# Norms of a two-decoder kernel on VectorE alone, memory chunks between a norm and the next stage, mixer chunks in another order

## What was changed

1. **Norm by token tile, on VectorE.** `norm` handles tile 0 wholly, then tile 1: two adds and statistics by halves, then (x - mean) * gain over 1024 columns, then * rstd + bias in two halves, with gain and bias from row tables. It writes `res` itself; GpSimd only computes `rstd` and loads the tables. Transposes read `res`, with a wait per half tile.
2. **Splitting from PSUM.** ScalarE copies PSUM rounded straight to `xh` (`widen`), VectorE subtracts PSUM - `xh` to `xl` (`narrow`): `xf` and the separate rounding copy go.
3. **`finish`.** The last two accumulating chunks are worked together, tile 0 in both, then tile 1. In an FFN the last hidden split is thus wanted after half a chunk.
4. **Fillers.** At five boundaries of the first decoder a key or value chunk of the memory stands between the last accumulation and the transposes. It uses one of the four banks that the boundary leaves free (`first_bank`: accumulation in banks 4 to 7, after the mixer 0 to 3). These chunks leave the mixer, which keeps k1 k2 k3 v0 in layer 0 and k3 v0 v1 in layer 1. Layer 1 after the mixer and after cross attention, and the boundary into the second decoder, have no filler. Where a filler stood, the next chunk is `feature_tiles_late`: the passes with `whi` first, the pass with `wlo` last, in two banks.
5. **Mixer.** The order is rf0 rf1 rq0 rq1 cc ch cb pu ri0 ri1 rg0 rg1, then the memory's. Levels begin with the fifth chunk (position 4) instead of the sixth. GpSimd does the convolution in pieces after the spreads 4 to 7, the first windows after spread 7, the rest after spread 8. The reciprocal is in two halves at positions 13 and 14. `w_out` is taken in the order o0 o3 o1 o2, the last two by `finish`.
6. **Second decoder.** `rms` works by halves, squares scaled by 1/32 before the sum; the gain comes from a row table on VectorE (`scaled`). `out` is stored in quarters.
7. **Start.** `mem` is transposed after the first gate and up chunk of the first FFN, not before them.
8. **All loops are unrolled,** both decoders' chunks are one stream with static addresses; `plan` lists it.

```diff
+MIX = ["rf0", "rf1", "rq0", "rq1", "cc", "ch", "cb", "pu", "ri0", "ri1", "rg0", "rg1"]
+TAIL = [["k1", "k2", "k3", "v0"], ["k3", "v0", "v1"]]
+FILL = {(0, 0): [(0, "k0")], (0, 1): [(0, "v1")], (0, 2): [(1, "k0")], (0, 3): [(1, "k1")], (1, 0): [(1, "k2")]}
...
-            for ring, name in ((A, "stream_a"), (B, "stream_b")):
-                stream, count = dram[name], ring.chunks
-                with sp.Fori(0, DEPTH) as l:
+            for c in range(len(PLAN)):
+                s = c % SLOTS
+                if c >= SLOTS:
+                    sp.wait_ge(split_ready[s], uses_to(c) - 1)
+                sp.dma_start(raw[:, s, :], dram["stream"][c * P:(c + 1) * P, :]).then_inc(raw_full[s], 16)
...
+            def feature_tiles_late(c, bank, ah, al, arrives):
+                wh, wl = parts(c, KT)
+                pe.wait_ge(hi_ready[c % SLOTS], uses_to(c))
+                for ft in range(2):
...
+                        nc.tensor.matmul(out, wh[:, k, cols], ah[:, k, :], start=(k == 0), stop=False)
+                        nc.tensor.matmul(out, wh[:, k, cols], al[:, k, :], start=False, stop=False)
+                chunk_in(c)
+                for ft in range(2):
+                    for k in range(KT):
+                        last = nc.tensor.matmul(ps[:, bank + ft, 0:TOK], wl[:, k, ft * P:(ft + 1) * P], ah[:, k, :],
+                                                start=False, stop=(k == KT - 1))
...
+            def finish(bank0, before, final, split=None):
+                for t in range(TT):
+                    rows = slice(t * P, (t + 1) * P)
+                    c, ah, al = before
+                    if t == 0:
+                        chunk_in(c)
...
+                    c, ah, al = final
+                    if t == 0:
+                        if split is not None:
+                            pe.wait_ge(split[0].sem, split[1])
+                        chunk_in(c)
...
+            def fillers(l, j):
+                for n, (layer, name) in enumerate(fill(l, j)):
+                    pe.wait_ge(added.sem, 4 * (4 * l + j) + n + 1)
+                    if name[0] == "k":
+                        feature_tiles(A(layer, name), first_bank(j) + n, mh, ml)
+                    else:
+                        token_tiles(A(layer, name), first_bank(j) + n, mh, ml)
...
+            def widen(r, bank0):
+                for b in range(4):
+                    act.wait_ge(turned.sem, 4 * r + b + 1)
+                    nc.scalar.activation(xh[:, 2 * b:2 * b + 2, :], bank_pairs(bank0 + b), ACT.Copy).then_inc(x_hi.sem, 1)
+            def boundary(l, j, c):
+                high(c + 2)
+                high(c + 3)
+                widen(4 * l + j + 1, 4 - first_bank(j))
+                for n, (layer, name) in enumerate(fill(l, j)):
+                    evict(layer, name, memory_home(name), bank_pairs(first_bank(j) + n))
...
+            def narrow(r, bank0):
+                for b in range(4):
+                    tiles = slice(2 * b, 2 * b + 2)
+                    dve.wait_ge(x_hi.sem, 4 * r + b + 1)
+                    nc.vector.tensor_tensor(xl[:, tiles, :], bank_pairs(bank0 + b), xh[:, tiles, :].bitcast(F32), ALU.subtract)\
+                        .then_inc(x_ready.sem, 1)
...
+                        nc.vector.scalar_tensor_tensor(ybuf[:, t, cols], res[:, t, cols], ALPHA, ps[:, bank0 + 2 * t + half, :],
+                                                       ALU.mult, ALU.add).then_inc(added.sem, 1)
...
+                    order.put(nc.vector.scalar_tensor_tensor(ybuf[:, t, :], ybuf[:, t, :], mv[:, t, 0:1], tabg,
+                                                             ALU.subtract, ALU.mult))
+                    order.settle()
+                    dve.wait_ge(rstd_ready.sem, 2 * q + t + 1)
+                    for half in range(2):
+                        cols = half_cols(half)
+                        nc.vector.scalar_tensor_tensor(res[:, t, cols], ybuf[:, t, cols], rstd[:, t:t + 1], tabb[:, cols],
+                                                       ALU.mult, ALU.add).then_inc(normed.sem, 1)
...
+            def boundary(l, j, c):
+                norm(l, j, c)
+                narrow(4 * l + j + 1, 4 - first_bank(j))
+                low(c + 2)
...
+                    if n in (13, 14):
+                        cols = half_cols(n - 13)
+                        order.put(nc.vector.reciprocal(RG[:, cols], RG[:, cols]))
...
+                for n in range(1, 9):
+                    spread(l, n)
+                    if n == 4:
+                        conv_product(l)
+                    if n == 5:
+                        conv_lag(l, 1)
+                    if n == 6:
+                        conv_lag(l, 2)
+                    if n == 7:
+                        conv_gate(l)
+                        narrow_windows(l)
+                wide_windows(l)
```

More of the change, by code:

```diff
@@ L488, in accumulate @@
                             for half in range(2):
-                                last = nc.tensor.matmul(
-                                    ps[:, 4 + 2 * t + half, :], a[:, k, rows], w[:, k, half * 512:(half + 1) * 512],
-                                    start=(first and k == 0 and n == 0), stop=False)
-                last.then_inc(chunk_done[s].sem, 1)
-            def turn(src, bank0, done=turned):
-                for t in range(TT):
-                    yield t
+                                last = nc.tensor.matmul(ps[:, bank0 + 2 * t + half, :], a[:, k, rows], w[:, k, half_cols(half)],
+                                                        start=(first and k == 0 and n == 0), stop=False)
@@ new lines, in mixer @@
+                for n, name, c in chunks:
+                    b = mixer_bank(l, n)
+                    if n >= 4 or n == 3 and fill(l, 0):
+                        pe.wait_ge(evacuated.sem, EVICTED[l, chunks[max(n - 4, 0)][1]])
+                    if n == 0 and fill(l, 0):
+                        feature_tiles_late(c, 0, xh, xl, 4 * l + 1)
+                    elif name in ("ri0", "ri1"):
+                        token_tiles(c, b, xh, xl)
+                    elif name[0] == "v":
+                        token_tiles(c, b, mh, ml)
+                    elif name[0] == "k":
+                        feature_tiles(c, b, mh, ml)
+                    else:
+                        feature_tiles(c, b, xh, xl, 4 * l + 1 if n == 0 else None)
+                    if 4 <= n <= 12:
+                        level(l, n - 4)
+                    if n == len(chunks) - 2:
@@ L1027, in _ @@
[L1027 to L1032 removed]
+                    nc.scalar.activation(yh[:, 2 * b:2 * b + 2, :], bank_pairs(b), ACT.Copy).then_inc(attn_hi.sem, 1)
+                high(A(l, "co3") + 1)
+            widen(0, 0)
+            high(1)
+            for l in range(DEPTH):
+                ffn(l, 0)
+                boundary(l, 0, A(l, "fd10"))
@@ L1052, in rms_widen @@
[L1052 to L1058 removed]
+                boundary(l, 2, A(l, "co3"))
@@ new lines, in _ @@
+            order.put(nc.vector.memset(eps[:], RMS_EPS))
+            order.settle()
+            narrow(0, 0)
+            low(1)
+            for l in range(DEPTH):
+                ffn(l, 0)
+                boundary(l, 0, A(l, "fd10"))
+                mixer(l)
+                boundary(l, 1, A(l, "o2"))
+                cross_attention(l)
+                boundary(l, 2, A(l, "co3"))
+                ffn(l, 1)
+                if l == 0:
+                    boundary(l, 3, A(l, "sd10"))
+            norm(1, 3, A(1, "sd10"))
```

1631 lines of the change are left out of this document (762 added, 869 removed).

## The program it belongs to

```python
# first decoder, each layer; ALPHA = 4 ** 0.25
h = layer_norm(ALPHA * h + 0.5 * swiglu(h, gate, up, down), g0, b0)       # FFN, D_FF = 2816
z = h @ w_in   # split into cb, cc, ch (256 each), rq, rf, ri, rg (512 each), pu (256)
mix = concat([short_gated_conv(ch, cb, cc), hgrn2(rq, rf, ri, rg), multiscale_pool(pu)]) @ w_out
h = layer_norm(ALPHA * h + mix, g1, b1)
h = layer_norm(ALPHA * h + cross_attn(h, mem, wq, wk, wv, wo), g2, b2)    # mem: 256 x 1024
h = layer_norm(ALPHA * h + 0.5 * swiglu(h, gate, up, down), g3, b3)
# second decoder, each layer
x = x + merged_attention(rms_norm(x, attn_norm)) @ w_out    # three attentions, 12 gate chunks
x = x + (silu(conv(u_gate)) * conv(u_val)) @ w_down         # u = rms_norm(x, mlp_norm) @ w_up
```

## The kernel as it stood

| | |
|---|---|
| median of three runs | 2265.1 us (2264.05 to 2268.37) |
| profiled execution, span | 2263.6 us |
| TensorE busy | 2106.8 us, 93% |
| VectorE busy | 1312.3 us, 58% |
| ScalarE busy | 1014.3 us, 45% |
| GpSimd busy | 287.5 us, 13% |
| moved from HBM | 348.24 MB, 154 GB/s |

### Profiler output for the unedited kernel

How to read it: one execution, slowest core, us unless ns; L and a number is a source line. 1 busy time by engine, 2 the same in 40 slices (tenths; PEclk the granted TensorE clock), 3 DMA queues, 4 the chain that set the end, 5 groups by cost and what they waited for, 6 DMA issues and landing times.

```text
span 2263.6 us, 36286 instructions
## 1 busy us (share of the span) xinstructions
PE 2106.8 (93%) x14608; PEld 1958.4 (87%) x14608; DVE 1312.3 (58%) x1273; ACT 1014.3 (45%) x1138; POOL 287.5 (13%) x201
## 2 busy tenths in 40 slices
PE   8997997979998997997979987999999989999999
PEld 7997996979988997996879977988899989888998
DVE  5446576464456446567464465445776644457665
ACT  4433534434334343544433435536455464454553
POOL 0002263020001002272020020300000003010000
PEclk9998998989998998998989998979999999899999
DMA  7553434345535553443345524413455444133553
GB/s 275 186 185 130 168 131 149 119 146 188 186 143 190 187 183 130 168 143 137 131 144 187 181 90 173 172 58 112 149 186 185 170 150 149 56 124 138 201 179 122
DMA packets 50574, 351.05 MB, mean 155 GB/s; under 512 B 5680, under 2 KB 6320, under 8 KB 9488
## 3 DMA queue, kind: packets, MB, share of 16 engines
q1 hardware_dynamic: 46928, 338.79, 42.4%
q0 software_dynamic: 2944, 10.18, 1.3%
q10 hardware_dynamic: 576, 0.35, 0.1%
HBM read 348.24 MB, written 1.05 MB: 154 GB/s over the span
## 4 chain that ended last, share of the span: by engine, by line
PE 64%; issue 27%; DVE 6%; POOL 1%; ACT 1%; DMA 0%; DVEq 0%; ACTq 0%; POOLq 0%; SPq 0%
PE ps L489 15%; PE ps L450 14%; PE ps L451 13%; PE ps L452 13%; DVE wlo L1217 1%; PE ps L465 1%; PE ps L466 1%; PE ps L464 1%; PE ps L480 1%; DVE xh L1252 1%; DVE xl L1254 1%; PE ps L559 1%; PE ps L636 1%; PE ps L656 1%; POOL rstd L1720 1%
## 5 line engine op out<-in xcount | busy, mean ns | idle before, releaser
L1217 DVE TENSOR_TENSOR wlo<-raw,whi 128x2048 fp32r<-128x2048 f32 x322 | 756.8, 2352 | 569.5 <-ACT whi L862 568.4
L450 PE MATMUL ps<-xh,whi 128*128 128x256 f32 x3168 | 918.9, 290 | 62.1 <-DVE xl L1254 53.4
L451 PE MATMUL ps<-xl,whi 128*128 128x256 f32 x3168 | 908.7, 287 | 0.0
L452 PE MATMUL ps<-xh,wlo 128*128 128x256 f32 x3168 | 908.0, 287 | 0.0
L862 ACT ACTIVATE whi<-raw 128x2048 fp32r<-128x2048 f32 x322 | 615.7, 1913 | 354.7 <-PE ps L489 195.2
L450 PEld LDWEIGHTS ps<-xh,whi 128*128 128x128 f32 x3168 | 622.1, 196 | 72.7 <-DVE xl L1254 56.2
L451 PEld LDWEIGHTS ps<-xl,whi 128*128 128x128 f32 x3168 | 621.5, 196 | 4.5 <-issue 2.4
L452 PEld LDWEIGHTS ps<-xh,wlo 128*128 128x128 f32 x3168 | 620.5, 196 | 0.0
L489 PE MATMUL ps<-whi,yh 128*128 128x512 f32 x576 | 179.0, 392 | 0.0
L489 PE MATMUL ps<-wlo,yh 128*128 128x512 f32 x576 | 177.9, 390 | 0.0
L489 PE MATMUL ps<-whi,yl 128*128 128x512 f32 x576 | 177.6, 389 | 0.0
(11 more groups left out here) (273 smaller groups left out, 2516.5 us busy)
## 6 DMA issues: line engine op xcount, KB each, us to landing
raw<-in_stream_a SPq DMA_DIRECT2D x196, 1024.0 KB, 4.7
raw<-in_stream_b SPq DMA_DIRECT2D x124, 1024.0 KB, 4.7
work<-in_ln_g POOLq DMA_DIRECT2D x8, 512.0 KB, 4.2
work<-in_ln_b POOLq DMA_DIRECT2D x8, 512.0 KB, 5.1
res<-in_x SPq DMA_DIRECT2D x1, 1024.0 KB, 5.4
work<-in_mem POOLq DMA_DIRECT2D x1, 1024.0 KB, 12.0
out<-res SPq DMA_DIRECT2D x2, 512.0 KB, 2.6
work<-in_con_b SPq DMA_DIRECT2D x1, 896.0 KB, 4.4
```

Of the source, the lines that this page charges most:

```text
L450: nc.tensor.matmul(out, wh[:, k, cols], ah[:, k, :], start=(k == 0), stop=False)
L451: nc.tensor.matmul(out, wh[:, k, cols], al[:, k, :], start=False, stop=False)
L452: last = nc.tensor.matmul(out, wl[:, k, cols], ah[:, k, :], start=False, stop=(k == KT - 1))
L1217: nc.vector.tensor_tensor(wlo[:, s, :], raw[:, s, :], whi[:, s, :].bitcast(F32), ALU.subtract)\
```

## A guess before measuring

TensorE, 93% busy, was taken to lose its winnable time waiting at stage boundaries. Terms -67.4 - 17 - 17 - 3 + 3.8 + 0.4 + 6 = -94.2 gave span 2169.4, predicted median 2171 us, range 2154 to 2196.

## Timing with the edit

New time over old: 0.9547, so faster.

The changed kernel takes 2163.0 us (median of four runs, 2162.31 to 2163.75), against 2265.2 us before: a ratio of 0.9547, 95% interval 0.9533 to 0.9560. 2171 was forecast, and the range was 2154 to 2196.

What follows compares the result with a forecast made beforehand.

Steps and rivals of the forecast that it cites:

- Filled boundaries: Five first-decoder boundaries with a filler: cost about 4.6 us each, 23 in place of 90.4 in all, so -67.4 us.
- Late pass: First chunk behind a filler, at the filled boundaries: 0.3 us of each boundary's cost for the late `wlo`.
- Unfilled boundaries and into the second decoder: Two layer 1 boundaries without filler: 9.9 us each, -17 in all; into the second decoder: 15 against 32.1, -17.
- The second decoder's FFN: Convolutional FFNs: TensorE stalls 2.6 us for the late hidden split; layer 0 counted 0, layer 1 +3.8 us.
- the boundary gain: Second decoder's own three boundaries: first matmul about 1.8 us sooner at two, -3 us; layer 0's gain eaten by the stall.
- The start: Kernel start: first matmul 1.8 to 2.9 us earlier, memory's 16 transposes of 3.3 us moved: +0.4, bounds -1 to +3.
- Unrolling: Unrolled loops and static addresses throughout: 0 us, bounds -1 to +5.
- Mixer: First decoder's two mixers: loss per layer from 5.1 to 8.2 us, late at level 3; +6 for both, bounds -4 and +24.
- The first (GpSimd's pieces make the levels late): Rival: GpSimd's convolution between spreads makes the mixer's levels the bound, 8 to 12 us more per mixer, 2192; chance 0.17.
- The second (the clock falls at filled boundaries): Rival: transposes don't keep the clock up at filled boundaries, 5 times 1.5 to 3 us, 2182; chance 0.13.
- The third: Rival: the mixer is no worse than before and the chains are as short as counted, 2161 us; chance 0.12.
- The fourth and fifth: Rivals: fillers run after the chain, 2200 us, chance 0.03; convolution and windows enter both mixers' level chain, 2267, chance 0.02.

## Review

### Why the prediction was right, and where its terms were off

**Filled boundaries**, -74.3 for -67.4. The mechanism is as told: the chain on VectorE ends at T+7.4 (forecast T+7.0 to 7.5), 1.6 us behind the filler's end, while the transposes run. TensorE and VectorE at the first, where T is 205.34:

```profile
211.09 2.36 PE L523 MATMUL ps<-con,res 128*128 128x128 f32 x16
```

```profile
211.33 1.41 DVE L1316 SCALAR_TENSOR_TENSOR res<-work,rstd 128x512 f32<-128x512 f32 x2 [0.53 <-POOL rstd L1687]
213.24 2.48 DVE L1231 TENSOR_TENSOR xl<-ps,xh 128x512 fp32r<-128x512 f32 x4 [0.50 <-ACT xh L907]
```

The term that was off is the transposes. I took 3.31 us for 16 from the start of the kernel and called it the price at the full clock; behind a filler 16 take 1.9, or 2.4 with a short wait. Those at the start did not run at the full clock, though the view prints 1.00 there (the last section has the rows). With a gap of 0.6 to 0.9 and a first chunk of 6.1 us with its late pass the boundary comes to 3.1 to 3.3 us. (The terms of the forecast add up to 4.5, not 4.6; and a mean granted clock of 0.64 over an old boundary is 72% of it at 1.2 GHz, not half.)

**Late pass.** Its cost was put at 0.3 us, and the first chunk takes 0.4 more; its worth was not counted. It is worth 5.7 us at each filled boundary.

**Unfilled boundaries and into the second decoder**, first matmul at T+7.5, T+7.8 and T+12.5, forecast T+7.6 twice and T+11.5. From the first matmul on the clock took 1.0 and 2.0 us at the two unfilled ones, forecast 2.3 each, and 0.6 into the second decoder, forecast 3.5. There the chain was 1.0 us longer than I had put and the clock 2.9 cheaper, and the second is luck: in the other kernels with the same instructions these three boundaries cost 8.3 to 9.6, 8.3 to 9.8 and 12.5 to 14.5 us.

**The second decoder's FFN.** The stall was forecast at 2.6 us in both layers and measured 2.35, but in layer 0 I left out the slow clock behind it (1.7), and the boundary gain was put at 1.8 us where 4.5 came. The run with the old form in layer 0 shows that stall and head start cancel there. That the forecast of 0 for the two together came out (-0.3) is luck: the loss was 1.6 us larger than put, and the gain 2.7. The two boundaries behind an attention gained 2.0 and 2.4 us, forecast 1.8 each and 1.5 in the sum. The last of them cost 8.7 us before, not the 8.4 of the prediction, whose stretch ended two matmuls early.

**The start.** Forecast +0.4, measured +0.5, but not for the reasons given. The first matmul comes 1.5 us earlier, not 1.8 to 2.9, since it now waits 4.99 us for the first weight split; the memory's transposes take 1.7 us, not 3.3; and the first two chunks take 1.8 us longer than two at the full clock, which the sum did not have. A wait of 1.09 us in the kernel before is gone.

**Unrolling.** Forecast 0: the FFNs of the first decoder take 181.0 us between their boundaries before and 181.0 to 181.1 after.

**Mixer.** Both halves of the sum held. The work alone takes 129.0 us in layer 0 (the kernel with the copy early and the pieces later), so the kernel before lost 134.15 - 129.0 = 5.2 us (forecast 5.1) and the changed one 7.9 (forecast 8.2): a gap of 6.4 and 1.5 of clock. The 8.2 is not what its own terms give: 4.5 and twice 1.08 (1.77 for 0.69) make 6.7, not 7.1, and with the clock's 1.6 and the 0.4 they come to 8.7. The cause was named too broadly, too. I blamed the round of splits, exponentials and products; the copy's input had been ready for 13 us and it stood behind them on ScalarE. When it moved, the levels kept pace but for 1.8 us.

**Rivals.** The first (GpSimd's pieces make the levels late) is worth 1.5 us of gap at level 3 and 0.8 to 1.0 of each mixer's time, not 8 to 12. The second (the clock falls at filled boundaries) fell: PEclk is 1.00 there, though TensorE does nothing but transposes for 1.9 to 2.4 us and then idles 0.6 to 0.9. The third named nearly the measured time, 2161, but on the ground that the mixers are no worse: they are, by 6.1 us. The fourth and fifth fell by the waits of the result.

**Not in the sum:** the attention of the second decoder's layer 0, 4.1 us longer with the same matmuls.

```profile
1381.93:1614.93 233.00, 229.13 (x1594) 204.72 (x1592) 118.69 (x140) 121.78 (x180) 28.95 (x12) 0.94 0.36 131
1826.82:2064.13 237.31, 233.44 (x1594) 208.50 (x1592) 119.31 (x140) 122.10 (x180) 28.95 (x12) 0.92 0.37 129
```

```profile
1276.76:1513.82 237.06, 233.16 (x1594) 208.15 (x1593) 120.15 (x141) 123.21 (x184) 29.51 (x13) 0.92 0.35 128
```

The first two lines are the kernel before, layers 0 and 1, the third the changed kernel's layer 0. TensorE's idle time is the same, 3.9 us; the granted clock is not. Over the kernels above this stretch took from 232.9 us at a mean granted clock of 0.94 to 238.7 at 0.91, and either layer had long and short ones; the longer, the lower the clock. What decides it was not tested and stays open. It is why an edit worth 2 us can measure 0 or 5.

### What to carry to other kernels

Before rewriting a slow stretch, look at which engine runs beside it and whether its work is urgent. Here one wait that let GpSimd start later gave 49.5 us where the whole change gave 102, and the rewrite without fillers ended at about the same boundary. Work that fills a gap pays only if every later wait of the stage can be moved past too: here the late pass decided it. An instruction whose input is ready but that stands behind one that waits, on an engine that works in program order, costs as much as a slow one; ask for each gap not only who released it, but how long its input had been there.

### What the runs showed of the hardware

A cast of 128x512 with one SBUF input took 0.43 us alone and 2.57 beside GpSimd, and a scaling of 128x1024 0.81 and 2.83, as hard hit as a subtraction with two SBUF inputs (0.69 and 2.71). A subtraction with one input in PSUM kept its 0.69 beside GpSimd's multiply. GpSimd's power of 128x1 took 0.56 us beside an addition of VectorE with one input in PSUM, 1.09 beside its scaling and 1.53 beside its product with two SBUF inputs, on average over 16. Sixteen transposes took 3.31 us at the start of the kernel before, with 1.00 printed for the clock and the DMAs full (first row), and 1.9 behind a chunk in the changed one (second row).

```profile
13.40:16.71 3.31, 3.31 (x17) 3.17 (x17) 3.28 (x4) 2.17 (x2) 1.67 (x3) 1.00 1.05 431
```

```profile
362.82:364.72 1.90, 1.90 (x18) 1.67 (x16) 0.43 (x1) 0.61 (x2) 1.10 (x2) 1.00 0.00 0
```

What made them slow at the start is the clock, not the DMAs. Three stretches of 3.20 us of the changed kernel, all filled with matmuls of 256 columns and with the DMAs at 0.96 or more:

```profile
15.46:18.66 3.20, 3.20 (x17) 3.20 (x17) 3.20 (x2) 2.87 (x2) 0.00 (x0) 1.00 1.02 345
19.36:22.56 3.20, 3.20 (x29) 3.20 (x28) 0.07 (x1) 0.00 (x0) 0.00 (x0) 1.00 1.04 429
1070.00:1073.20 3.20, 3.20 (x17) 3.20 (x17) 3.20 (x4) 1.08 (x1) 0.00 (x0) 0.50 0.96 334
```

The first holds 17 matmuls, as many as the third at 1.2 GHz; the second holds 29. The trace's records of the clock begin only at 18.9 us here and at 16.2 in the kernel before, and where there is none the view prints 1.00. Up to that time the distance from one matmul to the next tells the clock: 0.213 us before it, 0.12 right behind it, and in the traces of all the kernels above the short distance comes with the first record or after it, never before.
